# Second products accumulated onto ScalarE's copy of the first, in the feed-forward stage of an eight-core decoder trunk

### What does this kernel compute?

```python
hn = rmsnorm(h, norm_ffn)
up = hn @ w_up                                  # (B, S, 2*5632), K = 2048
upc, new_ffn = causal_dwconv(st_ffn, up, ffn_conv)
h = h + (jax.nn.silu(upc[..., :D_FF]) * upc[..., D_FF:]) @ w_down
```

### What does the change do?

- ScalarE copies the first product of a chunk (P1) straight into the PSUM banks of the second, and P2 adds onto that copy. The snapshot of P1 in SBUF and VectorE's addition L1612 go; ScalarE copies the finished quarter out instead. The same holds for dP1 and dP2: the snapshot d1 and one of the three row additions go.
- In busy cycles TensorE's order becomes P1, P3 (of the chunk before), P2, P4 (of the chunk before), dP1, P6, dP6, dP2, dP7, dP5, P5, dP4, dP3, P7; it was P1, P3, dP1, P6, dP2, dP6, P4, dP7, dP5, P2, dP4, dP3, P5, P7.
- The two row additions that are left (snapshots d2 and d3) move from GpSimd to VectorE. VectorE's and ScalarE's orders follow the new order of the products.
- dP1 computes 270 columns where it computed 268 (layer 0).

```diff
                 def P2(j):
-                    B[j] = pair_of_banks((l, "B", j), 2 if down_pair(j) is None else (0, 4, 6)[(turn[0] + 1) % 3])
-                    quarter(l, j, "P2", B[j], wb_t[:, ws[j][0] % NWB, 1024:2048], lambda c: x_quad(l, 8, c, 0), True)
+                    p.wait_ge(*a_quad.at(l, "B", j))
+                    quarter(l, j, "P2", B[j], wb_t[:, ws[j][0] % NWB, 1024:2048], lambda c: x_quad(l, 8, c, 0), False)
...
                     if part:
+                        P2(cur)
+                        P4(prev)
                         part["dP1"]()
+                        P6(cur)
+                        part["dP6"]()
+                        part["dP2"]()
+                        part["dP7"]()
+                        part["dP5"]()
+                        P5(cur)
+                        part["dP4"]()
+                        part["dP3"]()
+                        P7(cur)
+                        continue
...
                     at["D"] = pair_of_banks((l, "D", j), 2)
-                    product("dP1", at["D"], w(0), d_x(l, q, 0, 4, 0), True)
+                    at["Y"] = pair_for_scalar((l, "Y", j), (0, 4, 6)[turn[0] % 3])
+                    lo, x = fb(l, 0)[0], CT[l][:, FST[q] % 16:FST[q] % 16 + 4, :]
+                    for c in range(2):
+                        for k in range(4):
+                            ins = e.matmul(at["D"][:, c, 0:wq(l)], lhsT=w(0)[:, 128 * k:128 * k + 128], rhs=x[:, k, lo + 2 * c * n:lo + 2 * c * n + wq(l)], start=k == 0, stop=k == 3)
+                    ins.then_inc(*filled.up(l, "dP1", j))
...
-            def snap_1(l, j):
+            def seed_up(l, j):
                 a.wait_ge(*filled.at(l, "P1", j))
-                if j - 1 >= PLAIN:
-                    a.wait_ge(*v_quad.at(l, "C11", j - 1))
-                copied_quad(l, "snap1", j, snap1(l), banks_of(l, "A", j))
+                pair_free(l, "B", j)
+                copied_quad(l, "B", j, banks_of(l, "B", j), banks_of(l, "A", j))
+
+            def seed_down(l, j):
+                a.wait_ge(*filled.at(l, "dP1", j))
+                pair_free(l, "Y", j)
+                i = banks.of((l, "Y", j, 0))
+                copied_quad(l, "Y", j, ps_t[:, i:i + 2, 0:wd(l)], ps_t[:, 2:4, 0:wd(l)])
+
+            def upper_left(l, j):
+                a.wait_ge(*filled.at(l, "P2", j))
+                if j - 2 >= PLAIN:
+                    a.wait_ge(*v_tap.at(l, j - 2, 0, "state"))
+                copied_quad(l, "C11", j, quad(l, j, 0, 0), banks_of(l, "B", j))
+                quad_freed(l, "B", j, a_quad)
...
+            def row_sum_of(l, i, j):
+                q, m = down_pair(j)
+                r = slot_of[q, m + 1]
+                part = d_row(l, r, i == 3)
+                if i == 2:
+                    v.wait_ge(*s_in[r].at(l, q, m + 1))
+                else:
+                    v.wait_ge(*v_down.at(l, "22", j))
+                v.wait_ge(*a_quad.at(l, f"d{i}", j))
+                e.tensor_tensor(out=part, in0=part, in1=d_snap(l, i), op=ALU.add).then_inc(*v_down.up(l, f"row d{i}", j))
...
-            def upper(l, j):
-                v.wait_ge(*filled.at(l, "P2", j))
-                v.wait_ge(*a_quad.at(l, "snap1", j))
-                if j - 1 >= PLAIN:
-                    v.wait_ge(*v_tap.at(l, j - 1, 0, "state"))
-                e.tensor_tensor(out=quad(l, j, 0, 0), in0=banks_of(l, "B", j), in1=snap1(l), op=ALU.add).then_inc(*v_quad.up(l, "C11", j))
-                quad_freed(l, "B", j, v_quad)
...
-            def row_sums(l, j):
-                q, m = down_pair(j)
-                for i, name in ((1, "11"), (3, "22"), (2, "21")):
-                    part = d_row(l, slot_of[q, m + (i > 1)], i == 3)
-                    g.wait_ge(*v_down.at(l, name, j))
-                    g.wait_ge(*a_quad.at(l, f"d{i}", j))
-                    e.tensor_tensor(out=part, in0=part, in1=d_snap(l, i), op=ALU.add).then_inc(*g_row.up(l, i, j))
```

More of the change, by code:

```diff
@@ L66 @@
 U0_O = WSUM_O + 6 * 512
-S1_O = U0_O + 8 * WQMAX
+SN2_O = U0_O + 8 * WQMAX
 U1_O = KC * CUT2 + 2 * ROW
 T4_O = U1_O + 4 * WQMAX
-S2_O = U1_O + 8 * WQMAX
-DS4_O = S2_O + 4 * WQMAX
+U2_O = U1_O + 8 * WQMAX
+DS4_O = U2_O + 4 * WQMAX
 T2_O = WSUM_O
@@ L75 @@
 DSN_O = 8080
-DS2_O = DSN_O + 3 * (ROW // 2)
+DS2_O = DSN_O + 2 * (ROW // 2)
 LAG = 2
@@ L237 @@
         "v_set", "v_row", "v_bank", "v_gate", "v_diag", "v_conv", "v_ln", "v_cat", "v_sc", "v_pool", "v_res", "v_hist", "v_tap", "v_act",
-        "v_emb", "v_norm", "g_sum", "a_quad", "v_down", "v_quad", "v_wsum", "v_dsum", "v_dt", "g_row",
+        "v_emb", "v_norm", "g_sum", "a_quad", "v_down", "v_quad", "v_wsum", "v_dsum", "v_dt",
         "s_gain", "s_cst", "s_hist", "s_hp0", "s_hp1", "s_hs", "s_hf", "s_fo0", "s_fo1", "s_ns", "s_old", "s_wpl", "s_ptb", "s_ptw", "s_y0", "s_y1"]
@@ L288, in build_program @@
          v_set, v_row, v_bank, v_gate, v_diag, v_conv, v_ln, v_cat, v_sc, v_pool, v_res, v_hist, v_tap, v_act,
-         v_emb, v_norm, g_sum, a_quad, v_down, v_quad, v_wsum, v_dsum, v_dt, g_row,
-         s_gain, s_cst, s_hist, s_hp0, s_hp1, s_hs, s_hf, s_fo0, s_fo1, s_ns, s_old, s_wpl, s_ptb, s_ptw, s_y0, s_y1) = [signals[n] for n in SEMS[:52]]
+         v_emb, v_norm, g_sum, a_quad, v_down, v_quad, v_wsum, v_dsum, v_dt,
+         s_gain, s_cst, s_hist, s_hp0, s_hp1, s_hs, s_hf, s_fo0, s_fo1, s_ns, s_old, s_wpl, s_ptb, s_ptw, s_y0, s_y1) = [signals[n] for n in SEMS[:51]]
         s_st = [signals[f"s_st{i}"] for i in range(3)]
@@ L299, in build_program @@
         block = es.enter_context(nc.Block())
+        pair_before = {}
         XT, CT = (xa_t, xb_t), (xb_t, xa_t)
@@ L378, in build_program @@
         row_acc = lambda j, a: Hf((ACX_O if j % 2 else ACC_O) if a == 0 else ACC_O + 4 * WQMAX, ROW)
-        up_row = lambda l, j, a: Hf(U0_O if a == 0 else U1_O if j % 2 else U0_O + 4 * WQMAX, 4 * wq(l))
+        up_row = lambda l, j, a: Hf((U2_O if j % 2 else U0_O) if a == 0 else U1_O if j % 2 else U0_O + 4 * WQMAX, 4 * wq(l))
         quad = lambda l, j, a, side: up_row(l, j, a).rearrange("p (c w) -> p c w", c=2)[:, :, side * wq(l):(side + 1) * wq(l)]
-        snap2 = lambda l, j: Hf(S2_O + j % 2 * 2 * WQMAX, 2 * wq(l)).rearrange("p (c w) -> p c w", c=2)
-        snap1 = lambda l: Hf(S1_O, 2 * wq(l)).rearrange("p (c w) -> p c w", c=2)
+        snap2 = lambda l: Hf(SN2_O, 2 * wq(l)).rearrange("p (c w) -> p c w", c=2)
         snap4 = lambda l: Hf(S4_O, 2 * wq(l)).rearrange("p (c w) -> p c w", c=2)
@@ L403, in d_sum @@
             return t.rearrange("p (k c w) -> p k c w", k=4, c=2)
-        d_snap = lambda l, i: Uf(DSN_O + (i - 1) * (ROW // 2), 2 * wd(l)).rearrange("p (c w) -> p c w", c=2)
+        d_snap = lambda l, i: Uf(DSN_O + (i - 2) * (ROW // 2), 2 * wd(l)).rearrange("p (c w) -> p c w", c=2)
         d_wsum = lambda i: Ub(DS2_O, 512) if i == 2 else Hb(DS1_O if i == 1 else DS4_O, 512)
@@ L734, in pair_of_banks, with pair_for_scalar @@
                 return ps_t[:, i:i + 2, :]
+            def pair_for_scalar(name, i):
+                pair_before[name] = [old for old in banks.take_pair(name, i) if old is not None]
+                return ps_t[:, i:i + 2, :]
             def quarter(l, j, name, out, lhs, rhs, first):
@@ L756, in P1 @@
                     w = wb_t[:, ws[j][0] % NWB, 0:1024]
+                    B[j] = pair_for_scalar((l, "B", j), 2)
                     quarter(l, j, "P1", A[j], w, lambda c: x_quad(l, 0, c, 0), True)
@@ L760, in P7 @@
                     E[j] = pair_of_banks((l, "E", j), next_pair())
-                    p.wait_ge(*v_wsum.at(l, j, 4))
+                    p.wait_ge(*v_wsum.at(l, j, 3))
                     p.wait_ge(*v_quad.at(l, "T3", 1))
                     quarter(l, j, "P7", E[j], wb_t[:, ws[j][1] % NWB, 0:1024], lambda c: x_quad(l, 0, c, 1), True)
-                    filled.note("w", ws[j][0])
                 def P6(j):
-                    p.wait_ge(*a_quad.at(l, "snap1", j))
+                    p.wait_ge(*a_quad.at(l, "B", j))
                     p.wait_ge(*v_wsum.at(l, j, 2))
@@ L778, in P5 @@
                     p.wait_ge(*v_wsum.at(l, j, 1))
+                    p.wait_ge(*v_wsum.at(l, j, 4))
                     quarter(l, j, "P5", A[j], wsum(0), lambda c: xsum(l, 0, c), False)
+                    filled.note("w", ws[j][0])
                 def P3(j):
@@ L802, in seven @@
                     if part:
+                        P2(cur)
+                        P4(prev)
                         part["dP1"]()
+                        P6(cur)
[8 more added lines that the diff above has]
+                        continue
+                    if prev is not None:
+                        P4(prev)
                     if cur is not None:
                         P6(cur)
[L806 to L814, removed]
                         P2(cur)
[L816 to L819, removed]
                         P5(cur)
@@ L838, in dP1 @@
                     p.wait_ge(*v_act.at(l, FST[q] + FGS[q] - 1))
+                    p.wait_ge(*v_dt.at(l, q, 3, 3))
```

(86 more changed lines are left out.)

### What does the profiler show before the change?

How to read it: one execution, slowest core, us unless ns; L and a number is a source line. 1 busy time by engine, 2 the same in 40 slices (tenths; PEclk the granted TensorE clock), 3 DMA queues, 4 the chain that set the end, 5 groups by cost and what they waited for, 6 DMA issues and landing times.

```text
span 3112.6 us, 61951 instructions; the slowest of 8 cores (3096.0 to 3112.6 us)
## 1 busy us (share of the span) xinstructions
PE 2881.1 (93%) x22571; PEld 2135.2 (69%) x22571; DVE 2242.5 (72%) x3367; ACT 1067.6 (34%) x1720; POOL 770.9 (25%) x943
## 2 busy tenths in 40 slices
PE   7899999988988989999999999999888888899997
PEld 4566666877767767776666666677777777778664
DVE  3475448988889898865554752778888888888556
ACT  4132123433233333335541412233333333333465
POOL 0130240022222222225311303301222222222531
PEclk9999999999999999999999999999999999999998
DMA  8634766477667676776355449645767677777843
GB/s 199 142 75 86 111 152 122 81 171 170 152 165 177 154 185 157 178 166 137 57 106 124 73 78 172 145 77 112 175 155 184 157 177 159 162 177 163 182 75 117
DMA packets 180887, 436.50 MB, mean 140 GB/s; under 512 B 41328, under 2 KB 76912, under 8 KB 180592
## 3 DMA queue, kind: packets, MB, share of 16 engines
q0 software_dynamic: 70016, 213.48, 41.9%
q1 hardware_dynamic: 105552, 212.10, 20.6%
q10 hardware_dynamic: 5024, 6.98, 0.8%
HBM read 535.62 MB, written 102.48 MB: 205 GB/s over the span
## 4 chain that ended last, share of the span: by engine, by line
PE 64%; DVE 21%; issue 9%; DMA 3%; ACT 1%; DVEq 1%; SPq 0%; POOL 0%; ACTq 0%; POOLq 0%
PE ps L507 29%; PE ps L739 20%; DVE h L1594 9%; PE ps L833 8%; PE ps L702 6%; DVE h L1625 3%; PE ps L608 2%; DMA h<-hspill 1%; DVE h L1482 1%; DVE xb L1524 1%; DMA h<-xT 1%; DVE h L1500 1%; DVE h L1517 1%; DVE xa L1524 1%; DVE xb L1642 1%
## 5 line engine op out<-in xcount | busy, mean ns | idle before, releaser
L507 PE MATMUL ps<-xa,wb 128*128 128x364 bf16 (+7 forms) x3264 | 513.0, 317 | 22.5 <-DMA wb<-w_in 15.1
L507 PE MATMUL ps<-xb,wb 128*128 128x364 bf16 (+6 forms) x3264 | 497.6, 312 | 1.3 <-DVE xb L1642 1.0
L739 PE MATMUL ps<-U,h 128*128 128x270 bf16 (+1 forms) x2624 | 358.6, 292 | 129.4 <-DVE h L1594 122.1
L1127 ACT ACTIVATE h<-ps 128x540 f32<-128x540 f32 (+1 forms) x328 | 201.1, 613 | 769.3 <-PE ps L739 769.3
L507 PEld LDWEIGHTS ps<-xa,wb 128*128 128x128 bf16 x3264 | 318.5, 98 | 205.6 <-issue 31.1
L1625 DVE SCALAR_TENSOR_TENSOR h<-h,cstt 128x1056 f32<-128x1056 f32 (+1 forms) x328 | 425.6, 1298 | 15.0 <-ACT h L1170 6.4
L507 PEld LDWEIGHTS ps<-xb,wb 128*128 128x128 bf16 x3264 | 318.1, 98 | 170.9 <-issue 4.3
L739 PEld LDWEIGHTS ps<-U,h 128*128 128x128 bf16 x2624 | 264.6, 102 | 201.9 <-issue 145.9
L1170 ACT ACTIVATE h<-h,cstt 128x1072 f32<-128x1072 f32 (+1 forms) x164 | 192.8, 1175 | 258.9 <-DVE h L1603 251.3
L1594 DVE TENSOR_TENSOR h<-wb 128x1024 bf16<-128x1024 bf16 x82 | 276.0, 3366 | 0.0
L1850 POOL DMA_DIRECT2D wb<-w_up x176 | 96.3, 547 | 712.8 <-PE ps L739 618.9
(11 more groups left out here) (195 smaller groups left out, 4142.2 us busy)
## 6 DMA issues: line engine op xcount, KB each, us to landing
wb<-w_up POOLq DMA_DIRECT2D x176, 512.0 KB, 7.5
wb<-w_in POOLq DMA_DIRECT2D x68, 512.0 KB, 6.4
h<-hspill SPq DMA_DIRECT2D x64, 536.0 KB, 7.1
hspill<-h SPq DMA_DIRECT2D x64, 536.0 KB, 7.5
h<-hspill SPq DMA_DIRECT2D x64, 520.0 KB, 6.5
hspill<-h SPq DMA_DIRECT2D x64, 520.0 KB, 6.3
wb<-w_down POOLq DMA_DIRECT2D x64, 512.0 KB, 6.2
wb<-w_out POOLq DMA_DIRECT2D x32, 512.0 KB, 9.3
```

The lines of the kernel that those rows point to most:

```text
L507: ins = e.matmul(out, lhsT=lhs(k), rhs=rhs(k), start=first and k == ks[0], stop=key is not None and k == ks[-1])
L739: ins = e.matmul(out[:, c, 0:wq(l)], lhsT=lhs[:, 128 * k:128 * k + 128], rhs=rhs(c)[:, k, :], start=first and k == 0, stop=k == 7, skip_gr ...
L1127: e.activation(out=out, in_=bank, func=AF.Identity).then_inc(*a_quad.up(l, name, j))
```

### How long did it take before?

| what | value |
|---|---|
| time, median of 3 runs | 3110.89 us |
| profiled execution: its time | 3114.12 us |
| its span on the slowest core (core 3); all cores | 3112.6 us; 3096.0 to 3112.6 us |
| busy: TensorE (PE), VectorE (DVE), ScalarE (ACT), GpSimd (POOL) | 2881.1, 2242.5, 1067.6, 770.9 us |
| chain that ended last, by engine | PE 64%, DVE 21%, issue 9%, DMA 3% |
| granted TensorE clock, slowest core, mean | 0.977 |

### What happened to the run time?

Change in run time: -6.4%.

| what | before | after |
|---|---|---|
| median of all runs | 3112.42 us | 2913.29 us |
| ratio | | 0.9359, 95% interval 0.9338 to 0.9381 |
| span of the slowest core, profiled | 3112.6 us | 2909.6 us |
| granted TensorE clock, slowest core | 0.977 | 0.992 |
| busy: DVE, POOL | 2242.5, 770.9 us | 2029.0, 524.7 us |

What follows compares the result with a forecast made beforehand. TensorE's 20.4 us was to bound the 23.1 us busy cycle: 2.7 us times 64 is 173 us, minus 26 for waits, plus 19 for the clock, 166 us; 3110.9 - 166 = 2945 us, range 2895 to 3005 us.

Steps and rivals of the forecast that it cites:

- TensorE is held up by VectorE's first weight sum: In the 64 busy cycles, TensorE's steady wait is for this sum: 2.0 us in every cycle.
- The sum is long because GpSimd's additions contend with it: Sum takes 4.90 us against 0.68 us for an equal one, contending for SBUF with GpSimd's three row additions, 3.87 us.
- The change ends it by taking the additions off GpSimd: With the row additions off GpSimd, VectorE's first weight sum should fall to about 0.7 us.
- VectorE's work per cycle falls to 16.6 us: In a busy cycle, VectorE's work falls by 3.5 us from 20.1 to 16.6 us, under TensorE's 20.4 us.
- TensorE's own work bounds the cycle at 20.4 us: TensorE's 20.4 us of own work should bound the busy cycle after the change.
- The old cycle of 23.1 us: A busy cycle before the change has 168 matmuls and lasts about 23.1 us.
- 2.7 us: Gain per busy cycle, 23.1 less 20.4 us; times 64 it is 173 us.
- 0.4 us for waits that remain: Taken off the gain per busy cycle for waits left at dP4, where VectorE's chain is longest; 26 us in all.
- 0.3 us for the clock: Added per busy cycle, 19 us in all: clock 0.97 with gaps, 1.00 where TensorE ran without them.
- The strongest rival: VectorE's 16.6 us and ScalarE's new copies (P1-P2, dP1-dP2) loop serially with TensorE; no gain, about 3125 us; within 2%: 0.07.

### Why the prediction of 2945 us was right

The main cause of the gain of 199 us (3112.42 to 2913.29 us) is the end of an overlap between two engines: GpSimd's three row additions ran beside VectorE's first weight sum and held it for 4.8 us instead of 0.7, in 53 of the 64 cycles that also make down products (in 7 more it was the third sum). With nothing but those additions left out of the old kernel, it took 2894 us: the whole gain and some 18 us more.

- **TensorE is held up by VectorE's first weight sum.** Right. Its waits for VectorE's weight sums were 122.1 us over the span, and for two other VectorE operations 31.5 and 6.3 us; after the change all three are gone, and TensorE is busy 618 of 620 us in the stretch.
- **The sum is long because GpSimd's additions contend with it.** Right, and shown four ways. Without them it takes 0.68 us and the old kernel 2894 us; moved to VectorE in the old order, 0.68 us and 2947 us; made earlier on GpSimd in the old order, 0.68 us and 2956 us; held back in the new order until VectorE's sums begin, they stretch three other sums by about 1 us each, and the kernel takes 3022 us. The Trainium skill, page "SBUF — State Buffer", section "Who interferes with whom", says that a VectorE instruction with two SBUF inputs contends with a GpSimd instruction that reads SBUF, and one with at most one SBUF input outside some fast modes does not. The traces agree: beside GpSimd's additions a VectorE addition of 16 f32 elements took 1.28 us in place of 0.17, while one that reads PSUM and SBUF kept its 0.72 us.
- **The change ends it by taking the additions off GpSimd.** Only half right: the move of the last two to VectorE was not needed. With the new order kept and these two back on GpSimd the kernel takes 2911 us, the same. The new order releases a weight buffer three products earlier (after P5, where it was after P7), GpSimd passes its load earlier, and its additions end 0.13 us before the sum starts. That the release is what moved them was read from the program and the traces, not tried. Nor was the new order tried with all three additions in that place on GpSimd; the third takes 1.3 us, so the copy of dP1 into PSUM, which saves it, may count there.
- **VectorE's work per cycle falls to 16.6 us.** Right: 479.11 us busy in 560 us at 19.37 us a cycle is 16.6 us. A third addition on VectorE changed nothing (2913.6 us).
- **TensorE's own work bounds the cycle at 20.4 us.** That TensorE bounds it is right; the 20.4 us are the term that was mis-sized. They were TensorE's busy time in the old kernel over its matmuls, and that busy time was itself made longer by the waits. The cycle now takes 19.37 us in layer 0 and 18.82 us in layer 1 (262 columns). The old cycle of 23.1 us was right (23.02 us measured by the loads; 22.57 us in layer 1). So a cycle gave 3.7 us, where 2.7 us, less 0.4 us for waits that remain, plus 0.3 us for the clock had been forecast. Over the 58 steady cycles of both layers the 215 us were 152 us in which TensorE stood idle (2.6 us a cycle, the forecast 2.7 us) and 63 us of longer busy time, and the old trace says of what kind. In 28 of the cycles the granted clock fell to half for a few microseconds, nearly always just behind a wait of 2 us, which cost 1.5 us each: 42 us, or 0.7 us a cycle on the mean, where 0.3 us had been forecast. In cycles that kept the full clock TensorE was still busy 19.7 us in place of 19.4 us, its matmuls overlapping less at the edges of a wait: about 20 us. And the waits taken off at dP4, which had no row behind them, did not come: between 640 and 1200 us no wait of TensorE is left.
- **Not foreseen: a new wait of 16.2 us.** In cycles with no down part ScalarE now computes a tap before it copies P6, and P5 waits about 1 us for that copy. It returns part of the 215 us that the steady cycles gave and would account for most of the 18 us between the changed kernel and the old order without GpSimd's additions. That was read from the trace and not tried.
- **The strongest rival: VectorE and ScalarE's new copies form a serial loop with TensorE, 3125 us.** It did not close. No TensorE wait on a copy from PSUM to PSUM lies between 640 and 1200 us. Adding dP2 onto the copy of dP1 is worth nothing to the time while VectorE makes the row additions: undone, 2913.6 us. What the new order and the copy for the up products are worth together shows when VectorE makes three additions in either order: 2947 us old, 2914 us new. There the old order has 0.66 us of wait a cycle, 42.2 us in all, before P7. These two were not taken apart, since in the new order the second up product shares its banks with the down products.

The range of 2895 to 3005 us held the 2913 us. The forecast was 32 us too high: a gain of 166 us against 199 us. The gain was put too low by what the waits did to the clock and to the matmuls around them, and by the 0.4 us a cycle of waits that did not come.

### What carries over to other kernels?

A VectorE instruction far longer than its equals may be waiting, not working: look for a GpSimd compute instruction in the same microseconds, and try moving it in time before moving it to another engine. A move that adds no work to any engine gave 158 us here. When a bound by one engine is worked out from its busy time, take it from a stretch where that engine runs without gaps and at full clock; here busy time between waits was 20.4 us a cycle where 19.4 us were needed. After a reorder, look at the cycles that it was not made for.

### What did the runs show of the hardware?

- TensorE's granted clock can fall although its waits are short. In the old kernel it waited about 2 us in nearly every cycle of 22 to 25 us; in 28 of 58 such cycles the clock went from 1.00 to 0.50, in 27 of them within 1.2 us of the end of such a wait, and came back (after the wait of 2.06 us that ended at 1023.52 us, for one, 0.50 from 1024.50 to 1027.50 us). In the other 30 it held 1.00. What tells the two apart was not found out.
- GpSimd and VectorE can exclude each other over several instructions. Before, VectorE's sum began at 1017.68 us, while GpSimd was issuing a load (1017.42 for 0.70 us), then GpSimd's three additions ran from 1018.14 to 1022.01 us, and the sum ended at 1022.58 us. In the run where GpSimd's first addition began beside a running sum they took turns instead, one instruction each. The Trainium skill, page "SBUF — State Buffer", section "🔬 SBUF: two separate sides", says that whoever starts first keeps the shared ports for the whole instruction. The turn-taking agrees with it; the sum that began first by its record and still waited for all three does not, unless its record begins before it holds the ports. That was not tried.
- ScalarE's copy of 128x540 f32 takes 0.61 us from PSUM to PSUM and 0.62 us from PSUM to SBUF, and matmuls add onto what it wrote.
